# Scores of two attention steps in one block, the last attention tail set apart from loads, and a third output tile, in a fused decoder block

## The diff under test

In the attention loop TensorE computes the scores of steps g and g+1 together, ahead of the fill of each even slot; odd slots have fill and value sums alone. The scaling of WOA on VectorE goes from slot 144 to slot 146, behind the combination of the last chunk. The loads of WOC and of WB 24 wait for the last tail's transpose, and with WOC all loads behind it on GpSimd's queue; each product of WOA waits for the three tails of its token block. Two loads of w_ffn_in for the second half are issued ahead of the norm's steps, and one of w_ffn_out one step later. There are three output tiles, and the last tile's four transfers are issued two by SyncE and two by ScalarE.

```diff
-        OUTS = [V(o_AN + 12 * KB, F32, 1024), V(o_F + 6144, F32, 1024)]
+        OUTS = [V(o_AN + 12 * KB, F32, 1024), V(o_F + 6144, F32, 1024), V(o_F, F32, 1024)]
@@ tensor
             for g in range(NS + SK):
-                if g < NS:
+                if g < NS and g % 2 == 0:
                     scores(g)
+                    scores(g + 1)
                 for unit, half in FILL.get(g, ()):
                     unit_part(unit, half)
                 if g >= SK:
...
-                for i in range(3):
-                    q.wait_ge(d_an[i], d_an[i].at(NH * 8 - 1 - (NH * 8 - 1 - i) % 3))
+                for k in range(23 + 2 * m, 26 + 2 * m):
+                    q.wait_ge(d_an[k % 3], d_an[k % 3].at(k))
@@ scalar
+            q.wait_ge(dv_out, dv_out.at(NT - 1))
+            for m in range(2, 4):
+                e.dma_start(out=out4[NT - 1, m], in_=OUTS[(NT - 1) % 3][m * 32:(m + 1) * 32, :]).then_inc(
+                    d_out[(NT - 1) % 3].sem, 16)
@@ vector
-                if g == NS:
+                if g == NS + 2:
                     q.wait_ge(d_woa, d_woa.at())
                     e.tensor_scalar(out=WOA, in0=WOA, scalar1=gcol[:, 0:1], scalar2=None,
...
-                if t >= 2:
-                    q.wait_ge(d_out[t % 2], d_out[t % 2].at(t - 2))
-                e.scalar_tensor_tensor(out=OUTS[t % 2], in0=X1[t], scalar=rsC[:, t:t + 1], in1=fgbc,
+                if t >= 3:
+                    q.wait_ge(d_out[t % 3], d_out[t % 3].at(t - 3))
+                e.scalar_tensor_tensor(out=OUTS[t % 3], in0=X1[t], scalar=rsC[:, t:t + 1], in1=fgbc,
@@ gpsimd
             q.wait_ge(pe_conv, pe_conv.at(15))
+            q.wait_ge(d_an[1], d_an[1].at(31))
             e.dma_start(out=WOC, in_=woc3).then_inc(d_woc.sem, d_woc.up(by=16))
...
                 if hf == 0:
+                    load_fw(11)
+                    load_fw(12)
                     for t in range(8):
                         norm2(8 + t)
-                        if t == 2:
+                        if t == 3:
                             load_wo(2)
-                            load_fw(11)
-                            load_fw(12)
                     load_wo(3)
@@ sync
+                elif i == 24:
+                    q.wait_ge(d_an[1], d_an[1].at(31))
+                    q.wait_ge(dv_ada, dv_ada.at(23))
...
-                for m in range(4):
-                    e.dma_start(out=out4[t, m], in_=OUTS[t % 2][m * 32:(m + 1) * 32, :]).then_inc(
-                        d_out[t % 2].sem, d_out[t % 2].up(t, by=16))
+                for m in range(4 if t < NT - 1 else 2):
+                    e.dma_start(out=out4[t, m], in_=OUTS[t % 3][m * 32:(m + 1) * 32, :]).then_inc(
+                        d_out[t % 3].sem, d_out[t % 3].up(t, by=16))
```

More of the change, by code:

```diff
@@ L211, in program @@
         d_wo = [sig("d_wo%d" % i) for i in range(2)]
-        d_out = [sig("d_out%d" % i) for i in range(2)]
+        d_out = [sig("d_out%d" % i) for i in range(3)]
         d_tr = [sig("d_tr%d" % i) for i in range(2)]
@@ L1441, in load_wb @@
                     q.wait_ge(dv_y, dv_y.at('a', 7, 3))
-                elif i == 24:
-                    q.wait_ge(dv_ada, dv_ada.at(23))
                 elif 27 <= i < 40:
@@ L1515, in _ @@
                 q.wait_ge(dv_out, dv_out.at(t))
-                for m in range(4):
-                    e.dma_start(out=out4[t, m], in_=OUTS[t % 2][m * 32:(m + 1) * 32, :]).then_inc(
-                        d_out[t % 2].sem, d_out[t % 2].up(t, by=16))
-            q.wait_ge(d_out[0], d_out[0].at(14))
-            q.wait_ge(d_out[1], d_out[1].at(15))
+                for m in range(4 if t < NT - 1 else 2):
+                    e.dma_start(out=out4[t, m], in_=OUTS[t % 3][m * 32:(m + 1) * 32, :]).then_inc(
+                        d_out[t % 3].sem, d_out[t % 3].up(t, by=16))
+            d_out[0].up(NT - 1, by=32)
+            q.wait_ge(d_out[0], d_out[0].at(15))
+            q.wait_ge(d_out[1], d_out[1].at(13))
+            q.wait_ge(d_out[2], d_out[2].at(14))
     return nc, {**{name: s_.points for name, s_ in sigs.items()}, "place": place}
```

## The computation

```python
h = rmsnorm(x, norm1_g) * (1 + sc1) + sh1
q, k, v, glu, gates = split(h @ w_in)
a = diff_attention(q, k, v, lam, rel_bias)          # 4 heads, two softmaxes each, causal
a = rmsnorm(a, attn_sub_g) * (1 - lam_init) @ w_o_attn
u = u_lin * sigmoid(u_gate)
u = silu(layernorm(causal_depthwise_conv(u, conv_w, conv_b)))   # 31 taps
cv = u @ w_o_conv + b_o_conv
y = sigmoid(g_attn) * a + sigmoid(g_conv) * cv
x = x + gt1 * (y @ w_out)
h2 = rmsnorm(x, norm2_g) * (1 + sc2) + sh2
fg, fu = split(h2 @ w_ffn_in)                        # 2816 each
x = x + gt2 * ((silu(fg) * fu) @ w_ffn_out)
out = rmsnorm(x, final_g)
```

## The kernel as it stood

| what | us |
|---|---|
| median of 3 runs | 1088.67 (1087.66 to 1090.5) |
| the profiled execution, its time | 1089.34 |
| its span on the slowest core | 1087.8 (all cores 1080.1 to 1087.8) |
| TensorE matmuls busy | 998.4 (92%) |
| from 100 to 340 us: PE, ScalarE busy | 232.47, 183.67 of 240, clock 1.00 |
| 363.2 to 384.95 us: PE busy | 7.41 of 21.75, clock 0.82 |
| 784 to 850 us: PE busy | 61.69 of 66, clock 0.95, DMA share 0.96 |
| one exponential of scores (L724) | 0.977 |
| first quarter of w_ffn_out in the chain (L659 x176) | 19.39 |
| first gate matmuls after 384.95 in the chain (L549 x8) | 3.41 |

### Profiler output for the unedited kernel

The page is one execution under the profiler, slowest core; times in us unless marked ns, Lnnn a source line. Parts: engine busy times, 40 slices in busy tenths (PEclk is TensorE's granted clock), DMA queues, the critical chain, the costliest instruction groups (busy, mean ns, idle before and its releaser), DMA issues.

```text
span 1087.8 us, 19040 instructions; the slowest of 8 cores (1080.1 to 1087.8 us)
## 1 busy us (share of the span) xinstructions
PE 998.4 (92%) x6452; PEld 544.6 (50%) x6452; DVE 584.5 (54%) x1044; ACT 453.3 (42%) x883; POOL 284.0 (26%) x428
## 2 busy tenths in 40 slices
PE   0299998999999689999999999999998999999996
PEld 0154554545554334444444444444887544445885
DVE  5584547466345438747787844444435544433336
ACT  0472877767786325634446111111463111111221
POOL 0141526436166600011011011110333211110123
PEclk9999999999999989999999999999998999999998
DMA  8994250701161432479867099993196687881445
GB/s 295 288 211 42 26 88 11 89 23 33 28 69 28 68 53 40 68 181 251 178 204 107 1 143 143 143 143 39 32 176 108 133 102 100 101 106 18 55 54 156
DMA packets 151408, 112.51 MB, mean 103 GB/s; under 512 B 63504, under 2 KB 136464, under 8 KB 151312
## 3 DMA queue, kind: packets, MB, share of 16 engines
q0 software_dynamic: 105264, 48.24, 37.5%
q1 hardware_dynamic: 46048, 63.04, 20.5%
HBM read 140.62 MB, written 8.39 MB: 137 GB/s over the span
## 4 chain that ended last, share of the span: by engine, by line
PE 81%; DMA 9%; DVE 4%; issue 2%; ACT 1%; POOL 1%; SPq 1%; DVEq 0%; ACTq 0%; POOLq 0%
PE ps L646 14%; PE ps L642 14%; PE ps L659 10%; PE ps L474 5%; PE ps L467 5%; PE ps L622 5%; PE ps L595 5%; PE ps L520 5%; PE ps L549 4%; PE ps L498 4%; PE ps L422 3%; PE ps L610 3%; DMA mem<-w_in 2%; DMA mem<-mem 2%; PE ps L575 2%
## 5 line engine op out<-in xcount | busy, mean ns | idle before, releaser
L642 PE MATMUL ps<-mem 128*128 128x512 bf16 x704 | 166.3, 379 | 0.0
L646 PE MATMUL ps<-mem 128*128 128x512 bf16 x704 | 166.3, 379 | 0.0
L724 ACT ACTIVATE mem<-ps 128x1024 bf16<-128x1024 f32 (+1 forms) x144 | 140.4, 977 | 60.5 <-PE ps L498 59.5
L659 PE MATMUL ps<-mem 128*128 128x256 bf16 x1408 | 157.1, 275 | 6.4 <-DMA mem<-w_ffn_out 4.3
L827 ACT ACTIVATE mem<-ps 128x512 f32<-128x512 f32 x88 | 52.5, 597 | 257.2 <-PE ps L642 252.6
L659 PEld LDWEIGHTS ps<-mem 128*128 128x128 bf16 x1408 | 138.9, 99 | 25.0 <-issue 7.6
L1156 DVE SCALAR_TENSOR_TENSOR mem<-mem,ps 128x512 f32<-128x512 f32 x88 | 60.5, 687 | 134.0 <-ACT mem L827 133.9
L646 PEld LDWEIGHTS ps<-mem 128*128 128x128 bf16 x704 | 68.9, 98 | 83.0
L642 PEld LDWEIGHTS ps<-mem 128*128 128x128 bf16 x704 | 68.9, 98 | 82.4
L520 PEld LDWEIGHTS ps<-mem 128*128 128x128 bf16 x1088 | 72.8, 98 | 44.5 <-issue 16.7
L520 PE MATMUL ps<-mem 128*128 128x129 bf16 x1088 | 85.4, 221 | 8.0 <-DVE mem L963 6.1
(11 more groups left out here) (123 smaller groups left out, 1290.6 us busy)
## 6 DMA issues: line engine op xcount, KB each, us to landing
mem<-w_ffn_in POOLq DMA_DIRECT2D x44, 512.0 KB, 9.3
mem<-x SPq DMA_DIRECT2D x32, 512.0 KB, 10.0
mem<-w_adaT SPq DMA_DIRECT2D x32, 512.0 KB, 5.8
mem<-w_adaT SPq DMA_DIRECT2D x8, 1024.0 KB, 16.4
mem<-w_in POOLq DMA_DIRECT2D x32, 256.0 KB, 8.1
out<-mem SPq DMA_DIRECT2D x64, 128.0 KB, 2.2
mem<-w_ffn_out POOLq DMA_DIRECT2D x16, 384.0 KB, 11.4
mem<-w_ffn_out POOLq DMA_DIRECT2D x16, 320.0 KB, 10.2
```

Source lines behind the costliest of these rows:

```text
L642: I = e.matmul(bank(ba), lhsT=w[:, kc, fi * 128:(fi + 1) * 128], rhs=H2T[:, kc, sl], start=(kc == 0), stop=(kc == 7))
L646: I = e.matmul(bank(bu), lhsT=w[:, kc, 256 + fi * 128:256 + (fi + 1) * 128], rhs=H2T[:, kc, sl], start=(kc == 0), stop=(kc == 7))
L659: I = e.matmul(bank(b)[:, 0:256], lhsT=ACTT[f][:, t * 128:(t + 1) * 128], rhs=WO[k % 2][:, f, :], start=(f == 0), stop=(f == NF - 1))
L724: e.activation(out=PT[g % 4][:, :, 0:n], in_=two_banks(g)[:, :, 0:n], func=AF.Exp, scale=0.125).then_inc(ac_p.sem, ac_p.up(g))
```

## Timing with the edit

Run time went down by 2.4%.

| what | before | after |
|---|---|---|
| median time, same series, us | 1090.12 | 1062.57 |
| ratio, 95% interval | | 0.9757 (0.9743 to 0.977) |
| span of the profiled execution, slowest core | 1087.8 | 1060.4 |
| median span of the 8 cores | 1084.4 | 1057.5 |

A forecast was written before the change was run, and what follows sets the result against it. The prediction took TensorE to bound the kernel nearly everywhere. Gains of 9 us (scores), 15.5 (attention to gates), 6 (half boundary) and 3.5 (end) summed to 34 us, making 1055 us likeliest, range 1047 to 1068.

The forecast's parts named there:

- Attention to gates: Between attention and gates: tail first, each product waiting only for its own columns, so no TensorE idle; 15.5 us gained.
- the scaling of WOA, ahead of the last combination, made the tail late: VectorE before the gates: scaling WOA first starts the last tail's transpose late, among other loads; TensorE idles 12.63 us.
- Paired scores: Attention loop: pairing halves the blocks of scores, saving about 15 us of switching less waits for ScalarE; 9 us gained.
- The price of switching: Attention loop on TensorE: each block of scores costs about 0.2 us beyond its columns; 72 times 0.2 is about 15 us.
- the counterweight: Attention loop: a pair's second scores wait for the exponential just before, which ScalarE finishes late around chunk ends.
- Half boundary: Fourth FFN quarter, waiting for w_ffn_out: moving two FFN loads gains 6 us of the 7.2.
- The forecast's way there: Half boundary: two FFN loads leave the window of the norm's transposes, so GpSimd reaches the last load sooner.
- The end: Kernel end: a third tile starts the last scaling some 2.5 us earlier, two issues go to ScalarE; 3.5 us gained.
- The way to slower: Attention loop: paired scores idle ScalarE and TensorE in turn, 0.7 us a pair, 50 us in all: 1105 us; slower 0.03.

## Looking back

### Why the prediction was right in direction and somewhat off in size

I forecast 1055 us with 1047 to 1068, and 1062.57 was measured: 26.5 us saved where 34 were forecast. The main cause of the saving is that TensorE no longer stands for the last tail of attention. Between the last value sum and the last product of WOA (the output projection of attention) the median core went from 101.8 to 90.7 us, and with that one tail again waited for by every product and again flying beside other loads the stretch took 102.0 us.

- **Attention to gates, 15.5 us forecast, 11.1 measured: the mis-sized term.** The sum took 12.63 us of idle and nearly 3 us of slow matmuls behind it, both of the slowest core. That core had the longest stand of the eight, 12.6 us where the others had 9.2 to 11.6. It saved 13.8 us itself (104.5 less 90.7), the median core 11.1, and another core is the slowest now. A new wait of TensorE, 1.19 us behind ScalarE, took part of it too; with the scores of one step in every slot it is not there and the stretch takes 89.7 us, so it is a price of the pairing.
- **That the scaling of WOA, ahead of the last combination, made the tail late: this step failed.** With the scaling put back alone the kernel took 1062.15 us, no difference. The tail's next step, on GpSimd, was waiting behind sums of the convolution until 365.1 us anyway, and so the reordering moved the tail by 0.85 us on three of the eight cores and not at all on the others. Nor does the tail start sooner than before: ScalarE begins to write it 7.3 us after the start of the last value sum in the kernel before (median core) and 8.3 us after it in the changed one. What counted were the wait of each product for its own tails and the transpose kept apart from other loads. With the separate waits undone alone the stretch grew by 4.4 us, with the loads let go alone by 1.8, with both by 11.3: the waits hide a late landing, the held loads make the landing early (2.3 us after the issue on most cores in place of 8.1 to 10.6). The late scaling keeps a little: with it early, three cores took 93.3 us for the stretch in place of 90.7.
- **Paired scores, 9 us forecast, 7.0 measured in the attention stage.** The price of switching was right: an undisturbed pair takes 3.23 us in place of 3.44, and 72 x 0.21 is 15 us. The Trainium skill, TensorEngine Tiling (Array Packing), Key Properties, says that changing the tiling mode drains TensorE. The trace fits that, with 0.1 us lost at each entry and about as much inside the block of 64-row matmuls; no run tells a drain from another cost of the start. With the pairing undone alone the kernel took 1068.31 us, and the stage 6.3 us more. What I named as the counterweight, scores that wait for ScalarE's exponentials, is real but the smaller part of it, 3.4 us of some 9; with exponentials over half of the columns pairing is worth 7.7 us, not 15. The forecast left out two others. Value sums wait 7.0 us for VectorE, which multiplies the weights near the diagonal, in place of 4.2. And in 15 pairs where a chunk ends in an even step, next to nothing is gained: the next value sums come 0.37 us sooner than before to banks that ScalarE is still copying, by the one such place that I read.
- **Half boundary, 6 us forecast, 7.0 measured.** With the two FFN loads behind w_ffn_out's again the kernel took 1072.05 us and the FFN from the first quarter on 7.7 us more, which is the whole of it. The forecast's way there was half right. The transposes do land sooner (7.0 us in place of 10.7), but that does not let GpSimd reach the last load sooner (46.4 us after the first quarter's start on the median core, 46.3 with the FFN loads late); this step failed. The load itself flies 11.7 us in place of 17.1 (medians), since the four transfers of the two FFN loads (22.1 us from issue to landing, median) are out of its way.
- **The end, 3.5 us forecast, 1.6 measured.** Removing the wait for the output tile, 1.47 us, uncovered the norm: the last scaling now waits 1.28 us for GpSimd, which I had left out. This is read from the traces, no run undid it. Dividing the last four issues seems to have brought about 0.2 us: from the last scaling's end to the end of the span 3.6 us (1060.4 less 1056.77), before 3.8 (1087.8 less 1083.95).
- **The way to slower**, paired scores that leave ScalarE and TensorE idle in turn at 0.7 us a pair, did not come. Scores waited 3.4 us for exponentials in the whole stage.

### What to carry to other kernels

A stand-still read on the slowest core is worth there what it lasts, but the kernel only gains down to the next core: read the same wait on all cores before it goes into a sum. Where two edits attack one wait, from the side of the arrival and from the side of the need, either alone seems nearly enough and neither is worth its share; undo both to see what they hold. Reordering one engine in a chain brings little while the next engine of the chain is still busy, so look at the row of the follower before the step is priced.

### What the runs showed of the hardware

- One block fewer of 64-row matmuls between blocks of 128 rows saved 0.21 us, half of it in the value sums ahead (0.54 us for eight matmuls where the block follows, 0.45 where it does not), half in the block itself (0.54 us for eight, 0.32 for four).
- A transpose from SBUF to SBUF of 64 KB is at the mercy of other loads. From its issue to its landing it took 2.3 us alone on six of the eight cores of the changed kernel, 3.9 and 4.2 us on the other two, and 7.9 to 10.3 us where loads of 1 MB, 512 KB and 256 KB were issued around it.
- After 13.07 us of idle TensorE's next four matmuls took 1.86 us in place of 1.03 and the eight behind them 3.62 in place of 1.89; the granted clock there was 0.50, the lower of its two levels, 1.2 of 2.4 GHz. After 3.91 us the next four took 1.02 us, but the eight behind them 3.41. After 2.43 us the next four took 1.87 us, where another core of the same run kept 1.03 us and a clock of 1.00 after 2.71 us of idle. The length of the last stand alone does not tell the speed behind it, and the slow stretch can begin some matmuls later.
- VectorE's pair of L986 took 0.62 us with GpSimd idle (197.68 us in the trace of the changed kernel), and 1.29 and 2.49 us beside the sums of the convolution on GpSimd (347.93 and 360.36 us). The Trainium skill, SBUF — State Buffer, SBUF: two separate sides, calls the port pair of the two engines "an exclusive lock, not a bandwidth split". The long pairs fit that, and no run took the GpSimd sums away. Beside a small GpSimd instruction (128x2, 173.24 to 173.94 us) the pair at 173.35 us took 0.62 us as well.
